# Down projection as seven quarter products, with tokens on partitions up to the output

### What is the reference?

```python
        hn = rmsnorm_2(h, ffn_norm_w[i])
        gate, up = jnp.split(hn @ w_gate_up[i], 2, axis=-1)
        h = h + (jax.nn.silu(gate) * up) @ w_down[i]

        ple_gate = jax.nn.sigmoid(rmsnorm_2(h, ple_norm_w[i]) @ w_ple_gate[i])
        h = h + ple_gate * (p[i] @ w_ple_proj[i])
    return rmsnorm_2(h, final_norm_w)
```

### What was edited?

The down projection becomes seven products of quarters (11 of the 22 feed-forward blocks, 256 of the 512 tokens, 512 of the 1024 outputs each). Activations are stationary and 512 weight columns move, so that the result has tokens on partitions. GpSimd makes differences of the activation quarters, ScalarE and VectorE split them; the weight sums are made by 24 more accumulating or copying DMAs ahead of time, and the spill of four activation blocks goes. PSUM banks carry partial sums from product to product. The residual is transposed into the new layout (8 groups of 4 blocks), and the normed result is transposed back (8 groups) for the gate projection. That runs in nine units (one of 128 tokens x 512 outputs each, the last one halved). Four weight chunks serve the first four units, four more the rest. Root, gate product, last norm and output then work on tokens on partitions; two of the last norm's roots are made by VectorE in Newton steps. The product of the PLE embedding is stored in the new layout too. The core of the diff, mostly its added lines:

```diff
-DOWN_K = tuple(range(4, FFB)) + (0, 1, 2, 3)
+FK = FFB // 2
+SLICE = 128 * 512
+DRUN = FK * SLICE // 128
+DOWN_P = (1, 5, 6, 2, 7, 3, 4)
+DOWN = [(p, j) for p in DOWN_P for j in range(FK)]
+DOWN_BANK = {1: (0, 4), 2: (0, 4), 5: (2, 6), 6: (1, 5), 7: (1, 5), 4: (1, 5), 3: (3, 7)}
+TURN_BANK = (2, 6)
+PARTS = [(n, i) for n in range(1, 7) for i in range(6)]
+BLOCKS = [(0, 0), (1, 0), (2, 1), (3, 1), (2, 0), (3, 0), (0, 1), (1, 1)]
+XTURN = {(6, 3): 0, (6, 5): 1, (6, 7): 2, (6, 9): 3, (2, 1): 4, (2, 3): 5, (2, 5): 6, (2, 7): 7}
+HTURN = {(3, 3): 0, (3, 5): 1, (3, 7): 2, (3, 9): 3, (4, 5): 4, (4, 7): 5}
+UNITS = [(f, t, 0, 512) for f in range(2) for t in (2, 3, 0, 1)]
+UNITS[7:] = [(1, 1, 0, 256), (1, 1, 256, 256)]
+UNIT_BANK = (0, 4, 3, 7, 0, 4, 3, 7, 1)
...
-    for m in range(NB):
-        out += [("dn", 3 * m, 8, 128), ("dn", 3 * m + 1, 8, 128), ("dn", 3 * m + 2, 6, 128)]
-    out += [("pg", i, 8, 128) for i in range(8)]
+    out += [("dn", i, min(2, len(DOWN) - 2 * i), 512) for i in range((len(DOWN) + 1) // 2)]
+    out += [("pg", i, 2, 512) for i in range(8)]
...
+        oph, opl, ops = (opAh, opBh, opCh), (opAl, opBl, opCl), (sumA, sumB, sumC)
+        xt = (xt0, xt1, xt2, xt3)
...
+            if name == "st":
+                return PROD(PRODUCTS[2 * idx + 1])
+            if name == "dn":
+                return DONE(DOWN[min(2 * idx + 1, len(DOWN) - 1)])
+            if name == "pg":
+                return proj("pg", idx) if idx < 3 else PGU(3)
+            return PROJ((name, idx, pieces(name, idx) - 1))
...
+                    if name == "dn":
+                        if idx == 0:
+                            for k in range(69, 72):
+                                S_.wait_ge(*SUMS[k % 3](k))
+                        for h in range(loads(i)):
+                            p_, j = DOWN[2 * idx + h]
+                            e.dma_start(raw[:, i % NRAW, 512 * h:512 * h + 512], down_slice(*LEFT[p_], j)).then_inc(
                                 RAWIN[i % NRAW].sem, 16)
                         loaded[0] += 1
...
+            quarters = [w_all[DOFF + q * 128 * DRUN:DOFF + (q + 1) * 128 * DRUN] for q in range(4)]
+            sum_step(dsums[0], quarters[0], False, DRUN)
+            sum_step(dsums[1], quarters[0], False, DRUN)
+            sum_step(dsums[0], quarters[1], True, DRUN)
+            sum_step(dsums[1], quarters[2], True, DRUN)
+            sum_step(dsums[2], dsums[0], False, DRUN)
+            sum_step(dsums[2], quarters[2], True, DRUN)
+            sum_step(dsums[3], dsums[2], False, DRUN)
+            sum_step(dsums[3], quarters[3], True, DRUN)
...
+            for n, a_, b_ in ((1, "B", "A"), (2, "A", "D"), (3, "A", "C"), (5, "D", "B"), (6, "C", "D")):
+                G.wait_ge(*(PROD(PRODUCTS[-1]) if n < 3 else DONE((DOWN_P[n - 3], FK - 1))))
+                for i in range(6):
+                    G.wait_ge(*FV_(("a", FK - 1 if n == 1 else FK + min(2 * i + 1, FK - 1))))
+                    e.tensor_tensor(part(ops, n, i), side(a_, i), side(b_, i), ALU.subtract).then_inc(YI.sem, 1)
...
+            def columns_of_root():
+                bank(6)
+                for t_ in range(4):
+                    t = mm(PB[6][:, t_:t_ + 1], rsb[:, 128 * t_:128 * t_ + 128], ident[:, 0:1], True, True)
+                t.then_inc(NRM.sem, 1)
+                free[6] = [FV_(("columns", 0))]
+            def turn_in(i):
+                t_, f = BLOCKS[i]
+                bank(TURN_BANK[i % 2])
+                for k in range(4):
+                    t = e.transpose(PB[TURN_BANK[i % 2]][:, 128 * k:128 * k + 128], hh(xT, 4 * f + k, t_), ident)
+                t.then_inc(NRM.sem, 1)
+                free[TURN_BANK[i % 2]] = [FA(("x_in", i))]
+            def turn_back(i):
+                bank(TURN_BANK[i % 2])
+                T.wait_ge(*FV_(("x_d", i)))
+                for k in range(4):
+                    t = e.transpose(PB[TURN_BANK[i % 2]][:, 128 * k:128 * k + 128], half_of(i)[:, 128 * k:128 * k + 128], ident)
+                t.then_inc(NRM.sem, 1)
+                free[TURN_BANK[i % 2]] = [L2S(("h", i))]
+            for s_, (p_, j) in enumerate(DOWN):
+                n = DOWN_P.index(p_)
+                hi, lo, w = weights_of("dn", s_ // 2)
+                T.wait_ge(*WLO(w))
+                T.wait_ge(*(OPL((n, j // 2)) if n else LO(("a", j))))
+                if (p_, j) == (6, 3):
+                    columns_of_root()
+                if (p_, j) in XTURN:
+                    turn_in(XTURN[p_, j])
+                if (p_, j) in HTURN:
+                    turn_back(HTURN[p_, j])
+                if j == 0:
+                    if p_ == 6:
+                        T.wait_ge(*FA(("seed_d", 1)))
+                    if p_ in (7, 3):
+                        T.wait_ge(*FV_(("third", 1)))
+                    if p_ == 4:
+                        T.wait_ge(*FV_(("late", 1)))
+                for tb in range(2):
+                    b = DOWN_BANK[p_][tb]
+                    if j == 0 and p_ in (1, 5):
+                        bank(b)
+                    c = slice(128 * tb, 128 * tb + 128)
+                    t = mm3(PB[b][:, :], oph[n % 3][:, j, c], opl[n % 3][:, j, c], hi[:, s_ % 2, :], lo[:, s_ % 2, :],
+                            j == 0 and p_ in (1, 5), j == FK - 1)
+                t.then_inc(DONE.sem, 1)
+                if (p_, j) == (5, FK - 1):
+                    free[2], free[6] = [FA(("p5_d", 0))], [FA(("p5_d", 1))]
...
+            for i in range(8):
+                free[(0, 4, 1, 5, 3, 7, 1, 5)[i]] = [FV_(("x_d", i))]
+            for i, (f, t_, c0, wd) in enumerate(UNITS):
+                b = UNIT_BANK[i]
+                bank(b)
+                if i in (1, 2):
+                    turn_back(5 + i)
+                for j in range(4):
+                    hi, lo, w = weights_of("pg", 4 * f + j)
                     T.wait_ge(*WLO(w))
...
+                    for q in range(2):
+                        k = 2 * j + q
+                        T.wait_ge(*H4L(max(BLOCKS.index((t_, x)) for x in range(k // 4 + 1))))
+                        t = mm3(PB[b][:, 0:wd], hh(hhi4, k, t_), hh(hlo4, k, t_), hi[:, q, c0:c0 + wd], lo[:, q, c0:c0 + wd],
+                                k == 0, k == 7)
+                    if i == 3 and j < 3:
+                        t.then_inc(PROJ.sem, 1)
+                t.then_inc(PGU.sem, 1)
+                free[b] = [PGT(i)]
...
+                copy(opAh[:, u, :], act_of(u, 0, 1, 256)[:, 0, :], scale=-1.0).then_inc(HI.sem, 1)
...
+            def part_high(n, i):
+                if n == 4:
+                    A.wait_ge(*DONE((DOWN_P[1], FK - 1)))
+                    A.wait_ge(*FV_(("a", FFB - 1)))
+                    src = side("D", i)
+                else:
+                    A.wait_ge(*YI((n, i)))
+                    src = part(ops, n, i)
+                copy(part(oph, n, i), src).then_inc(OPH.sem, 1)
+            def down_seed(tb):
+                A.wait_ge(*DONE((1, FK - 1)))
+                A.wait_ge(*FV_(("a", FFB - 1)))
+                copy(PB[DOWN_BANK[6][tb]][:, :], PB[DOWN_BANK[1][tb]][:, :]).then_inc(FA.sem, 1)
+            def down_fifth(tb):
+                A.wait_ge(*DONE((5, FK - 1)))
+                copy(p5d[:, tb, :], PB[DOWN_BANK[5][tb]][:, :]).then_inc(FA.sem, 1)
+            def turned_in(i):
+                A.wait_ge(*NRM(("x", i)))
+                copy(half_of(i), PB[TURN_BANK[i % 2]][:, :]).then_inc(FA.sem, 1)
+            def square_of(i):
+                t_, f = BLOCKS[i]
+                A.wait_ge(*FV_(("x_d", i)))
+                e.activation(dump[i % 4], half_of(i), ACT.Square, scale=1 / 16, accum_out=psq[:, f, t_:t_ + 1]).then_inc(FA.sem, 1)
...
+            SQUARES = {24: (0, 1), 31: (2, 3), 35: (4, 5)}
+            HIGHS = {31: 0, 32: 1, 33: 2, 34: 3, 37: 4, 38: 5}
+            made = 0
+            for c in range((len(DOWN) + 1) // 2):
+                conv("dn", c)
+                while made < len(PARTS) and 7 * made < 9 * (c + 1):
+                    part_high(*PARTS[made])
+                    made += 1
+                if c in (7, 8):
...
+            def gate(i):
+                f, t_, c0, wd = UNITS[i]
+                A.wait_ge(*PGU(i))
+                A.wait_ge(*RSQ((f"ple{t_ - t_ % 2}", "exp")))
+                if i > 1:
+                    A.wait_ge(*DTAIL(("x", i - 2)))
+                e.activation(tmpf[:, i % 2, 0:wd], PB[UNIT_BANK[i]][:, 0:wd], ACT.Tanh, scale=rp[:, t_:t_ + 1]).then_inc(PGT.sem, 1)
...
+            gate_root(2)
+            conv("pg", 3, 0)
+            square_of(6)
...
+            for i in range(len(UNITS)):
+                gate(i)
+                if i < 2:
+                    turned_high(6 + i)
+                if i == 3:
+                    conv("pg", 7, 0)
+                if i:
+                    final_square(i - 1)
             e.preload_act_table_set(EXPLN)
...
+            final_square(len(UNITS) - 1)
+            A.wait_ge(*RF((1, "all")))
```

(174 more changed lines are left out.)

379 lines of the change are left out of this document (144 added, 235 removed).

### What does the profiler show before the change?

The page is one execution under the profiler, slowest core; times in us unless marked ns, Lnnn a source line. Parts: engine busy times, 40 slices in busy tenths (PEclk is TensorE's granted clock), DMA queues, the critical chain, the costliest instruction groups (busy, mean ns, idle before and its releaser), DMA issues.

```text
span 1189.5 us, 17906 instructions
## 1 busy us (share of the span) xinstructions
PE 1167.8 (98%) x7362; PEld 985.2 (83%) x7362; DVE 757.3 (64%) x1197; ACT 554.4 (47%) x886; POOL 97.3 (8%) x114
## 2 busy tenths in 40 slices
PE   7999999999999999999999989999999999999997
PEld 5887778788777887887777788889999999888886
DVE  6786555555567765548887785596767676444455
ACT  5425444536625445214547445465555555322254
POOL 0191011111000100100000200000000000100000
PEclk9899999999999999999999999999999999999999
DMA  9763279999721433992112101136655555633321
GB/s 375 290 205 113 67 261 313 243 271 327 180 71 54 133 111 117 336 244 67 54 59 84 36 4 37 48 113 215 219 181 183 179 194 173 239 98 98 102 87 73
DMA packets 57792, 185.97 MB, mean 156 GB/s; under 512 B 6544, under 2 KB 6672, under 8 KB 52592
## 3 DMA queue, kind: packets, MB, share of 16 engines
q1 hardware_dynamic: 47088, 127.29, 32.1%
q0 software_dynamic: 9776, 56.10, 17.3%
q10 hardware_dynamic: 848, 1.45, 0.3%
HBM read 178.52 MB, written 52.43 MB: 194 GB/s over the span
## 4 chain that ended last, share of the span: by engine, by line
PE 89%; DVE 4%; ACT 3%; issue 1%; DMA 1%; POOL 0%; ACTq 0%; DVEq 0%
PE pb L752 86%; PE pb L1015 1%; PE pb L843 1%; DMA aR<-a_spill 1%; DVE wlo L2059 1%; ACT Y L1501 1%; DVE xqs L2062 0%; DVE xT L2059 0%; DVE xlo L2059 0%; PE pb L1176 0%; ACT xhi L1501 0%; DVE tmpf L2059 0%; DVE ssq L2059 0%; ACT xq L1501 0%; ACT outT L1501 0%
## 5 line engine op out<-in xcount | busy, mean ns | idle before, releaser
L2059 DVE TENSOR_TENSOR wlo<-raw,whi 128x1024 fp32r<-128x1024 f32 (+1 forms) x210 | 254.8, 1215 | 112.9 <-ACT whi L1501 112.0
L752 PE MATMUL pb<-hhi,wlo 128*128 128x512 f32 (+2 forms) x696 | 271.1, 389 | 2.6 <-DVE wlo L2059 2.6
L752 PE MATMUL pb<-hhi,whi 128*128 128x512 f32 (+2 forms) x696 | 270.3, 388 | 0.0
L752 PE MATMUL pb<-hlo,whi 128*128 128x512 f32 (+2 forms) x696 | 269.0, 395 | 0.7 <-DVE tmpf L2059 0.7
L1501 ACT ACTIVATE whi<-raw 128x1024 fp32r<-128x1024 f32 (+1 forms) x210 | 214.6, 1037 | 84.1 <-DMA raw<-w_all 66.0
L752 PE MATMUL pb<-xlo,whi 128*128 128x256 f32 x616 | 174.9, 284 | 0.5 <-DVE xlo L2059 0.4
L752 PE MATMUL pb<-xhi,wlo 128*128 128x256 f32 x616 | 174.3, 283 | 0.0
L752 PE MATMUL pb<-xhi,whi 128*128 128x256 f32 x616 | 174.3, 283 | 0.0
L752 PEld LDWEIGHTS pb<-hlo,whi 128*128 128x128 f32 (+1 forms) x696 | 130.9, 188 | 30.6 <-issue 3.3
L752 PEld LDWEIGHTS pb<-hhi,wlo 128*128 128x128 f32 (+1 forms) x696 | 131.0, 188 | 30.3 <-DVE wlo L2059 3.5
L752 PEld LDWEIGHTS pb<-hhi,whi 128*128 128x128 f32 (+1 forms) x696 | 130.7, 188 | 27.3
(11 more groups left out here) (417 smaller groups left out, 1873.0 us busy)
## 6 DMA issues: line engine op xcount, KB each, us to landing
raw<-w_all SPq DMA_DIRECT2D x121, 512.0 KB, 4.2
w_sums<-w_all POOLq DMA_DIRECT2D x30, 1024.0 KB, 13.6
raw<-w_sums SPq DMA_DIRECT2D x88, 256.0 KB, 2.9
raw<-w_all SPq DMA_DIRECT2D x66, 256.0 KB, 3.1
w_sums<-w_sums POOLq DMA_DIRECT2D x10, 1024.0 KB, 11.0
adab<-ada_d SPq DMA_DIRECT2D x12, 512.0 KB, 11.8
gbt<-ada_d SPq DMA_DIRECT2D x12, 512.0 KB, 7.4
raw<-w_all SPq DMA_DIRECT2D x13, 384.0 KB, 3.1
```

Source lines behind the costliest of these rows:

```text
L752: return e.matmul(out, lhs, rhs, start=start, stop=stop, skip_group_check=True)
L2059: return e.tensor_tensor(out, a, b, op)
```

### What were the times without the change?

| what | value |
|---|---|
| time, median of 3 runs | 1190.33 us (1190.3 to 1191.18) |
| profiled execution, its span | 1189.5 us |
| TensorE busy | 98% of the span |
| VectorE busy | 64% |
| ScalarE busy | 47% |
| GpSimd busy | 8% |
| share of TensorE in the chain that ended last | 89% |
| 512 KB weight load, issue to landing | 4.2 us (median) |
| 256 KB weight load from the stored sums | 2.9 us (median) |

### What did the forecast say?

The prediction took TensorE to bound the kernel's end and VectorE its tail. TensorE's end near 1175 us plus a 17 us tail gave 1192, plus 0.8 for the time over the span: 1193 us, range 1185 to 1200.

### What happened to the run time?

New time over old: 1.0221, so slower.

The changed kernel takes 1217.01 us (median of 4 runs, 1215.21 to 1220.1) against 1190.32 us before (4 runs): ratio 1.0221, interval 1.0203 to 1.0239, 26.7 us slower. The profiled execution spans 1218.3 us; it was the slowest of the four (1220.1 us), and the one profiled further down without the differences was the fastest of its four (1198.28 us), so these two profiles lie further apart than the medians.

The account below looks back on a forecast made before the run.

Parts of the forecast that it names:

- The matmuls: Down projection: 528 matmuls become 462, 66 fewer at 0.227 us each, taking 15.0 us off TensorE's path.
- The transposes: TensorE's stream: 64 one-block transposes at 0.11 us come in, 7 us, while the 32 at the end go.
- VectorE has about 2.1 us of work per 2.7 us of down matmuls: Down projection: VectorE's work fits within TensorE's matmul time, so only 1 us of further stalls is allowed.
- The wait at the fifth gate unit: Gate projection: TensorE waits 3.3 us for newly split weights, plus 2.5 us for the last chunk's late load; together 5.8.
- The tail: After TensorE's end: VectorE's roots, outputs and gate products in order, then norm and store, 17 us against 11.1 before.
- The strongest other side: Gate and tail: second weights ready about when needed, small operations overlap, both costs shrink; 1182 us, faster (chance 0.20).
- "Slower": Whole kernel: the time comes out above the kernel before, chance 0.53, against same 0.27 and faster 0.20.
- The terms for TensorE's end: Matmuls saved, transposes and norm sums added, gate wait and further stalls: TensorE ends near 1175 instead of 1178.4 us.

### Why was the prediction wrong?

The change makes the kernel 26.7 us slower, 1217.0 against 1190.3 us. The main cause is that GpSimd's 30 differences of activation quarters slow VectorE, which splits the weights for TensorE. With the differences left out the kernel takes 1201.6 us, 15.4 less; with the differences made into a buffer that nobody reads, it takes 1217.0 again. So it is GpSimd's work beside VectorE's that costs the time, and not a wait for its results.

- **The matmuls: right.** The prediction took 66 fewer matmuls at 0.227 us for 15.0 us. An undisturbed product of 66 takes 14.96 us.
- **The transposes: right.** 7 us were counted for 64 blocks at 0.11; a group of four takes 0.44 us in the changed stream.
- **"VectorE has about 2.1 us of work per 2.7 us of down matmuls", so only 1 us of further stalls: the step that failed.** The price of VectorE's operations was read where GpSimd rests, and GpSimd's differences had no term in the sum. While GpSimd makes them, the 1024-column subtraction mostly takes 2.31 us instead of 1.23 and the 512-column one 1.78 instead of 0.69. A chunk's 2.1 us of work then becomes up to 4.6 (2.31 and 9/7 of 1.78); in the changed kernel one weight subtraction followed the other every 4.0 us (six chunks between 1020.3 and 1044.2 us), and TensorE uses a chunk up in 2.7. The lead of two chunks was gone inside the first product, 8.6 us after its start; the first three products took 17.4, 20.8 and 22.0 us instead of 15.0, 15.0 and, without the differences, 18.7. In place of 1 us, waits and a lower clock took 19.7 us of the down projection: it lasted 131.8 us, where 462 matmuls, transposes and the root's columns come to some 112.
- **Left out of the sum: the embedding's load.** Two DMAs of 1 MB, released when the fifth product ends, run beside weight loads, whose median landing rises from 2.9 to 6.5 us, and TensorE waits 4.5 us. Loading the embedding in eight pieces, one after another, gave 1211.5 us, 5.5 less. But this cost hangs on the main cause: with the differences left out and the embedding still loaded by two DMAs, the weight loads land after 6.2 us and TensorE waits only 0.9; around the start of the load the split weights are then 5.1 us ahead of their use, and not 1.3. With the load in pieces and four gate chunks for all units on top of that, the sixth product was no shorter (20.7 us against 20.1).
- **Left out too: two engines that go in turn.** Near the end of the down projection VectorE applies the gain to a transposed block, ScalarE casts it, and only then casts the next weights, for which VectorE waits: 4.1 us from one weight subtraction to the next, where TensorE takes 3.2 us for a chunk's matmuls and a group of transposes. With the differences left out, the embedding in pieces and four gate chunks for all units the kernel took 1194.3 us, and TensorE waited 1.9 us there; with ScalarE's casts of these blocks one chunk later as well, it took 1191.3 us and the wait was 0.4.
- **The wait at the fifth gate unit: right, a little small.** 5.8 us were forecast, since the second four weight chunks are split only after the fourth unit. With the first four chunks used for all units the kernel took 1210.4 us, 6.65 less. TensorE idled 3.5 us for the first of these chunks, where 3.3 were forecast; the last chunk's late load, put at 2.5 us, showed as 1.4 us in the kernel without the differences, and in the changed kernel the clock fell behind the first wait instead.
- **Left out as well: the third and fourth gate chunk.** TensorE waits 2.2 and 0.6 us for them at the start of the gate projection. No run was made for this wait.
- **The tail: right in kind.** VectorE's order sets the end, 15.7 us after TensorE's; 17 were forecast, and 11.1 it was before.
- **The strongest other side**, weights ready about when needed and small operations that overlap, did not come: the wait was there, and the small operations ran at 0.17 us one after another.
- **The side and the arithmetic.** "Slower" was given the largest chance, 0.53, for the wait at the fifth gate unit and for the tail: together 2.7 us more than the kernel before. The side came out so, but most of the 26.7 us for a reason that was not foreseen. The terms for TensorE's end add up to 1175.8 us, where 1175 was written; this is not what failed.

Why does the change gain nothing even without these costs? With no differences, piecewise loading, four gate chunks and later casts it took 1191.3 us, level with before. There the down projection is 6.3 us shorter (114.1 against 120.4): of the 15.0 us, 6.2 went to the 56 transposes inside it and 1.0 to the root's columns, and most of the rest to short waits. The gate projection is 2.0 us longer, with waits of 1.6 and 0.8 us for its third and fourth chunk, and the tail 4.6 longer. This balance is read from stages; the tail and the wait for the third and fourth gate chunk were not changed by a run of their own. The four costs overlap, so the single gains (15.4, 5.5 and 6.65 us) are not shares of one sum: three together gave 22.75.

One rule bears on the main cause. The Trainium skill ("SBUF — State Buffer", section "SBUF: two separate sides") says that VectorE, with two inputs in SBUF, and a GpSimd operation that reads SBUF contend for one pair of ports that is held for a whole instruction, so that the other blocks. The trace agrees in kind: most of the operations are longer by about the same 1.08 us at 512 and at 1024 columns, where a shared bandwidth would have stretched both in proportion. The ports themselves are not seen in a trace, so this mechanism is not shown, only the slowing.

### What carries over to other kernels?

Price an operation in the company it will have: before work is put on an idle GpSimd, ask which VectorE operations run at the same time and whether they feed the bottleneck. A share of busy time with room to spare (here 2.1 of 2.7 us) is no margin when each operation can become 1.1 us longer. Then follow what comes free together: a large load released by a milestone, or a split that waits for a gate, costs most where the weight stream has the smallest lead (here a wait of 4.5 us with split weights 1.3 us ahead, 0.9 with 5.1).

### What did the runs show of the hardware?

VectorE's slowing beside GpSimd was not in proportion: 1.23 mostly became 2.31 us (1024 columns) and 0.69 became 1.78 (512). GpSimd's difference itself took 1.8 us for 512 columns, where a two-input operation of its shape took about 1.3 in the kernel before; GpSimd's spans are rough in this profile.

TensorE's clock made waits dearer, but not always. In the changed kernel, behind waits of 2.2 and 0.6 us at the start of the gate projection, the granted clock was 0.50 (the 1.2 GHz level), and matmuls came every 0.43 us instead of 0.23:

```profile
1154.00:1159.00 5.00, 5.00 (x15) 3.99 (x14) 1.71 (x3) 2.62 (x4) 0.00 (x0) 0.50 0.34 105
1159.00:1174.00 15.00, 15.00 (x69) 12.32 (x69) 4.85 (x8) 3.23 (x7) 0.00 (x0) 1.00 0.00 1
```

Without the differences, waits of 2.3 and 0.8 us at the same place left the clock at 1.00. A wait of 3.5 us at the fifth gate unit lies in the first of these stretches of that kernel, and the clock stayed at 1.00 (2.4 GHz) in it and behind it:

```profile
1152.00:1158.00 6.00, 2.54 (x12) 1.81 (x11) 3.92 (x5) 3.52 (x4) 0.00 (x0) 1.00 0.11 9
1158.00:1162.00 4.00, 3.09 (x14) 2.24 (x12) 1.65 (x2) 1.67 (x3) 0.00 (x0) 1.00 0.29 118
```

In the changed kernel's profile 35 matmuls of the down and gate projections came at the slow step, about 7 us (35 at 0.2) of its 1218.3; with the differences made but unused 21 did, and in the profile without the differences none.
